# An encoder layer on one core: differential scores in one stacked fp32r pass, and another order of the first loads

**Profile.** How to read it: one execution, slowest core, us unless ns; L and a number is a source line. 1 busy time by engine, 2 the same in 40 slices (tenths; PEclk the granted TensorE clock), 3 DMA queues, 4 the chain that set the end, 5 groups by cost and what they waited for, 6 DMA issues and landing times.

```text
span 2054.6 us, 27752 instructions
## 1 busy us (share of the span) xinstructions
PE 1907.7 (93%) x8296; PEld 1262.9 (61%) x8297; DVE 1114.4 (54%) x1905; ACT 821.8 (40%) x1396; POOL 454.2 (22%) x395
## 2 busy tenths in 40 slices
PE   5999989997998999998898988999999999999992
PEld 3464647574465447886575446777777777777771
DVE  6794625235253225103332747777777777777774
ACT  3013424233244011115302124666666666666654
POOL 7300000101001221000003402334333343333340
PEclk9999999998999999999999998999999999999996
DMA  6210000000024002303202267999999999999975
GB/s 207 82 41 21 1 21 21 1 1 1 0 103 164 31 30 92 115 0 108 82 1 92 88 243 275 340 312 345 299 357 325 350 313 352 311 326 328 323 220 199
DMA packets 100731, 334.91 MB, mean 163 GB/s; under 512 B 20519, under 2 KB 50331, under 8 KB 75712
## 3 DMA queue, kind: packets, MB, share of 16 engines
q1 hardware_dynamic: 77632, 278.33, 36.3%
q0 software_dynamic: 21888, 51.58, 10.2%
q10 hardware_dynamic: 1152, 4.19, 0.5%
HBM read 301.38 MB, written 60.82 MB: 176 GB/s over the span
## 4 chain that ended last, share of the span: by engine, by line
PE 62%; DMA 23%; DVE 5%; ACT 4%; issue 4%; SPq 1%; POOLq 0%; POOL 0%; DVEq 0%; ACTq 0%
DMA acc<-arena,idx_out 22%; PE psum L854 14%; PE psum L1196 7%; PE psum L1008 5%; PE psum L1216 4%; PE psum L1055 4%; PE psum L910 4%; PE psum L883 3%; PE psum L942 3%; PE psum L1106 3%; PE psum L1044 3%; PE psum L827 3%; PE psum L1085 1%; PE psum L1099 1%; PE psum L1183 1%
## 5 line engine op out<-in xcount | busy, mean ns | idle before, releaser
L1963 DVE TENSOR_TENSOR gu_lo<-gu_w,gu_hi 128x1024 fp32r<-128x1024 f32 x296 | 343.1, 1221 | 146.0 <-ACT gu_hi L1509 146.0
L854 PE MATMUL psum<-arena 128*128 128x512 f32 (+1 forms) x640 | 284.8, 605 | 8.8 <-issue 3.2
L1509 ACT CAST gu_hi<-gu_w 128x1024 fp32r<-128x1024 f32 x296 | 288.9, 1059 | 7.5 <-issue 7.5
L1216 PE MATMUL psum<-arena 128*128 128x512 f32 x592 | 273.8, 605 | 1.2 <-ACT arena L1536 1.2
L1196 PE MATMUL psum<-gu_hi,xgT_hi 128*128 128x512 f32 x592 | 238.3, 403 | 1.1 <-DVE xgT_lo L1953 1.1
L1196 PE MATMUL psum<-gu_hi,xgT_lo 128*128 128x512 f32 x592 | 232.3, 392 | 0.0
L1196 PE MATMUL psum<-gu_lo,xgT_hi 128*128 128x512 f32 x592 | 231.9, 392 | 0.0
L854 PEld LDWEIGHTS psum<-arena 128*128 128x128 f32 (+1 forms) x640 | 121.1, 191 | 163.3 <-issue 159.1
L799 POOL DMA_INDIRECT acc<-arena,idx_out x74 | 130.3, 1761 | 394.7 <-DMA acc<-arena,idx_out 339.2
L1659 DVE TENSOR_REDUCE negm<-psum 128x1 f32<-128x256 f32 (+7 forms) x128 | 84.1, 672 | 187.9 <-PE psum L914 187.7
L1543 ACT COPY arena<-psum 128x1024 f32<-128x1024 f32 x74 | 75.1, 1015 | 258.3 <-PE psum L1216 200.8
(11 more groups left out here) (270 smaller groups left out, 2838.4 us busy)
## 6 DMA issues: line engine op xcount, KB each, us to landing
gu_w<-in_exp_wg SPq DMA_DIRECT2D x65, 1024.0 KB, 7.9
gu_w<-in_exp_wu SPq DMA_DIRECT2D x65, 1024.0 KB, 8.6
arena<-in_exp_wd SPq DMA_DIRECT2D x65, 1024.0 KB, 9.3
h_res<-arena SPq DMA_DIRECT2D x16, 512.0 KB, 2.6
arena<-h_res SPq DMA_DIRECT2D x16, 512.0 KB, 7.1
arena<-in_xkv SPq DMA_DIRECT2D x8, 1024.0 KB, 7.6
arena<-in_w_in SPq DMA_DIRECT2D x12, 512.0 KB, 6.1
arena<-in_x SPq DMA_DIRECT2D x8, 512.0 KB, 5.9
```

The lines of the kernel that those rows point to most:

```text
L854: mm = nc.tensor.matmul(dst[0:m, HALF * half:HALF * half + HALF], w[:, k, c0:c0 + m], hT[:, k, HALF * half:HALF * half + HALF], start=(k = ...
L1216: mm = nc.tensor.matmul(wide[1][:, HALF * c:HALF * c + HALF], hT_exp[:, b, k, :], wd_w[b][:, k, HALF * c:HALF * c + HALF], start=(k == 0), ...
L1509: nc.scalar.copy(gu_hi[b][:, q // 2, U * (q % 2):U * (q % 2) + U], gu_w[b][:, q // 2, U * (q % 2):U * (q % 2) + U]).then_inc(gu_rounded, 1)
L1963: nc.vector.tensor_tensor(gu_lo[b][:, q // 2, cols_q], gu_w[b][:, q // 2, cols_q], gu_hi[b][:, q // 2, cols_q].bitcast(F32), ALU.subtract) ...
```

**Old kernel.**

| | before |
|---|---|
| median of 3 executions | 2058.18 us (2057.16 to 2061.34) |
| profiled execution, its own time | 2056.42 us |
| span of its records | 2054.6 us |
| TensorE busy | 1907.7 us, 93% of the span |
| VectorE / ScalarE / GpSimd busy | 1114.4 / 821.8 / 454.2 us |
| window 180 to 240 us (group 0): PE / DVE / ACT busy | 58.54 / 44.64 / 31.42 us |
| window 260 to 330 us (group 1 with projections): PE / DVE / ACT busy | 63.90 / 19.05 / 17.97 us |
| 88 projection matmuls of 512 columns, fp32 | 75.80 us from 41.85 us on |
| one recorded matmul of 512 columns on rounded operands (line 1196, the experts) | 392 ns mean |

**Task.**

```python
q = aq.reshape(b, s, DIFF_HEADS, 2, DIFF_QK).transpose(3, 0, 2, 1, 4)   # 4 heads, 2 maps, 32
k = ak.reshape(b, s, DIFF_HEADS, 2, DIFF_QK).transpose(3, 0, 2, 1, 4)
scale = DIFF_QK ** -0.5
s1 = einsum('bhqd,bhkd->bhqk', q1b, k1) * scale      # per block of 128 queries
s2 = einsum('bhqd,bhkd->bhqk', q2b, k2) * scale
p1 = softmax(where(mask, s1, -inf)); p2 = softmax(where(mask, s2, -inf))
o = einsum('bhqk,bhkd->bhqd', p1 - lam * p2, v)      # mask: chunks of 64, causal
```

**Change tried.** Three things. The projected q and k of groups 0 and 1 are split into a rounded high part (fp32r, ScalarE) and a remainder (fp32r, VectorE), and GpSimd's queue starts 16 transfers for each of the four items that lay them out per head and map as four blocks of 32 rows: high, high, low, low for q, and high, low, high, low for k. One fp32r matmul of 128 rows then gives a map. The split buffers lie in the place of the norm's scale and bias rows (`gb`), so they wait for the last residual tile; one pair of buffers serves all four items, each waiting for the transfers of the one before. The parameter rows are started from ScalarE's queue. On SyncE's queue the first weights go ahead of input tiles 4 to 7, and `gb` comes after the third weights. Two memsets of 128x4096 on GpSimd go away.

```diff
+        qk_hi = nc.alloc_sbuf_tensor_at("qk_hi", [P, S], F32R, offset=gb_at)
+        qk_lo = nc.alloc_sbuf_tensor_at("qk_lo", [P, S], F32R, offset=gb_at + 4 * U)
+        QK_ORDER = [("q", 0), ("k", 0), ("q", 1), ("k", 1)]
+        SPREAD = 16 * 16
...
# SyncE: the parameter rows leave this queue; then
-            for n in range(N_W):
+            load_w(0)
+            for t in range(4, NT):
+                sp.dma_start(xnorm["in"][:, t, :], x_dram[t]).then_inc(x_loaded[t], 16)
+            for n in range(1, N_W):
                 load_w(n)
+            load_gb("ln_in_g", "ln_in_b")
...
# GpSimd
-            nc.gpsimd.memset(qkv0[:, 0:4 * U], 0.0).then_inc(q_zeroed, 1)
-            nc.gpsimd.memset(qkv1[:, 0:4 * U], 0.0).then_inc(q_zeroed, 1)
+            def spread(what):
+                pool.wait_ge(qk_split, QK_ORDER.index(what) + 1)
+                for n in range(4):
+                    for r in range(4):
+                        lower = (r >= 2) if what[0] == "q" else (r % 2 == 1)
+                        dst = diff_q[what[1]][32 * r:32 * r + 32, n, :] if what[0] == "q" \
+                            else diff_k[what[1]][n // 2][32 * r:32 * r + 32, n % 2, :]
+                        pool.dma_start(dst, (qk_lo if lower else qk_hi)[32 * n:32 * n + 32, :]).then_inc(qk_spread, 16)
+            for what in QK_ORDER:
+                spread(what)
...
# TensorE
+                if kind == "diff":
+                    pe.wait_ge(qk_spread, 2 * SPREAD * (group + 1))
-                        q, k = Q[slot][:, 2 * parity + m, :], K[slot][:, 0, :]
+                        q, k = diff_q[group][:, 2 * parity + m, :], diff_k[group][parity][:, m, :]
...
# ScalarE, in projected(what)
+                elif what in QK_ORDER:
+                    j = QK_ORDER.index(what)
+                    act.wait_ge(res_ready, NT)
+                    if j:
+                        act.wait_ge(qk_spread, SPREAD * j)
+                    nc.scalar.mul(qk_hi[:, :], src, 32 ** -0.5 if kind == "q" else 1.0).then_inc(qk_rounded, 1)
+                    act.wait_ge(qk_split, j + 1)
+                    act.sem_inc(wide_read, 1)
+                    return
-                    if group < 2:
-                        for m in range(4):
-                            last = nc.scalar.mul(Q[slot][32 * m:32 * m + 32, m, :], src[32 * m:32 * m + 32, :],
-                                                 32 ** -0.5)
...
# VectorE: the four remainders, after taps 28 and 37 and after the last tap
+            SPLIT_AFTER_TAP = (28, CONV_K + 6)
+            def split_scores(j):
+                what = QK_ORDER[j]
+                dve.wait_ge(qk_rounded, j + 1)
+                nc.vector.scalar_tensor_tensor(qk_lo[:, :], wide[item_of[what] % 2],
+                                               32 ** -0.5 if what[0] == "q" else 1.0, qk_hi[:, :].bitcast(F32),
+                                               ALU.mult, ALU.subtract).then_inc(qk_split, 1)
+                    if n in SPLIT_AFTER_TAP:
+                        split_scores(SPLIT_AFTER_TAP.index(n))
+            for j in range(len(SPLIT_AFTER_TAP), len(QK_ORDER)):
+                split_scores(j)
```

More of the change, by code:

```diff
@@ L195, in build @@
         w_ring = cut(N_W * W_SLOT).rearrange("p (n c) -> p n c", n=N_W)
+        gb_at = -(-nc.sbuf_base // 32) * 32
         gb = sb("gb", [P, 2 * U])
@@ L266, in build @@
         q_zeroed = sem("q_zeroed")
+        qk_rounded, qk_split, qk_spread = sem("qk_rounded"), sem("qk_split"), sem("qk_spread")
         dve_step = sem("dve_step")
@@ L354, in build @@
         SLOT_OF = {0: 0, 1: 1, 2: 0, 3: 1, 4: 0}
-        Q_ZEROED = {0: 1, 1: 2, 2: 3, 3: 4, 4: 5}
+        Q_ZEROED = {2: 1, 3: 2, 4: 3}
+        qk_hi = nc.alloc_sbuf_tensor_at("qk_hi", [P, S], F32R, offset=gb_at)
+        qk_lo = nc.alloc_sbuf_tensor_at("qk_lo", [P, S], F32R, offset=gb_at + 4 * U)
+        diff_q = [placed(f"diff_q{g}", (16 + 8 * g) * U, 4, S) for g in range(2)]
+        diff_k = [[placed(f"diff_k{g}{n}", ((20 + 8 * g, 12 + 2 * g)[n]) * U, 2, S) for n in range(2)]
+                  for g in range(2)]
+        QK_ORDER = [("q", 0), ("k", 0), ("q", 1), ("k", 1)]
+        SPREAD = 16 * 16
         Y_CHUNK = {"diff": 0, "swa": 4, "fox": 6}
@@ L494, in _ @@
                 sp.dma_start(xnorm["in"][:, t, :], x_dram[t]).then_inc(x_loaded[t], 16)
[L496 to L517, removed]
             def load_gb(g, b):
@@ L521, in load_gb @@
                 sp.dma_start(gb[:, U:2 * U], bcast(b, D)).then_inc(gb_loaded, 16)
-            load_gb("ln_in_g", "ln_in_b")
             def store_residual(ln):
@@ L1262, in ln_copy, with param_rows @@
                                      scale=cols[:, r[0] + k:r[0] + k + 1]).then_inc(pt_copied, 1)
+            def param_rows(row, src):
+                act.dma_start(rows[row:row + src.shape[0], 0:src.shape[1]], src).then_inc(rows_loaded, 16)
+            for r, g, b in ((0, "ln_in_g", "ln_in_b"), (16, "ln1_g", "ln1_b"), (32, "ln2_g", "ln2_b")):
+                for row, name in ((r, g), (r + 8, b)):
+                    src = ins[name]
+                    src = src.rearrange("(k p) -> k p", p=P) if len(src.shape) == 1 \
+                        else src.rearrange("o (k p) -> (o k) p", p=P)
+                    param_rows(row, src)
+            for row, name in ((R_CONVB, "conv_b"), (R_CLNG, "conv_ln_g"), (R_CLNB, "conv_ln_b")):
+                param_rows(row, ins[name].rearrange("o (k p) -> (o k) p", p=P))
+            for half in range(2):
+                act.dma_start(rows[R_SUBG:R_SUBG + 1, 64 * half:64 * half + 64],
+                             ins["diff_subln_g"]).then_inc(rows_loaded, 16)
+            for c in range(2):
+                param_rows(R_CONVW + CONV_K * c, ins["conv_w"][0, :, P * c:P * c + P])
             for t in range(3):
@@ L1269, in _ @@
             ln_root(0, 3)
+            for n, name in enumerate(("diff_lq1", "diff_lk1", "diff_lq2", "diff_lk2")):
+                act.dma_start(lamv[:, n, :], bcast(name, 32)).then_inc(params_loaded, 16)
+            act.dma_start(sink[:, :], bcast("swa_sink", 4)).then_inc(params_loaded, 16)
+            act.dma_start(foxb[:, :], bcast("fox_fb", 4)).then_inc(params_loaded, 16)
             for k in range(KD):
@@ L1290, in projected @@
                     last = nc.scalar.activation(sig[:, n, :], src, ACT.Sigmoid)
+                elif what in QK_ORDER:
[7 more added lines that the diff above has]
+                    return
                 elif kind == "q":
                     act.wait_ge(q_zeroed, Q_ZEROED[group])
-                    if group < 2:
-                        for m in range(4):
-                            last = nc.scalar.mul(Q[slot][32 * m:32 * m + 32, m, :], src[32 * m:32 * m + 32, :],
-                                                 32 ** -0.5)
[L1297 to L1301, removed]
+                    for p in range(2):
+                        m = p if group > 2 else (n - 2) + 2 * p
+                        last = nc.scalar.mul(Q[slot][64 * p:64 * p + 64, m, :], src[64 * p:64 * p + 64, :],
+                                             0.125)
                 elif kind == "k" and group > 2:
```

**Estimate beforehand.** It took the loop of maxima, exponentials and scaling to bound group 0 and TensorE to lead in group 1. Start -2.5, handover +3.5, group 1 -4 and group 0 -1 summed to -4 us: 2054 us, range 2046 to 2064.

**Outcome.**

| | before | after |
|---|---|---|
| median | 2058.37 us (9 runs) | 2063.57 us (9 runs) |
| profiled execution / its span | 2056.42 / 2054.6 us | 2066.82 / 2065.0 us |
| TensorE busy | 1907.7 us | 1883.2 us |
| window 180 to 240 us: PE / DVE / ACT busy, PEclk | 58.54 / 44.64 / 31.42, 0.97 | 45.77 / 44.04 / 30.34, 0.84 |
| window 240 to 330 us: PE busy, PEclk | 83.60, 1.00 | 77.92, 0.94 |

A forecast was written before the change was run, and what follows sets the result against it.

The forecast's parts named there:

- The start, 2.5 us gained: Ahead of the first projection: no 1.5 us wait for weights and a normalisation of 0.8 instead of 3.1 us, together about 2.5 us earlier.
- The taps end some 5 us later, still in time: VectorE's convolution taps before the attention: they would end some 5 us later, without delaying it.
- The strongest way against it: Each small transfer takes 1.2 us of GpSimd, spreads grow 6 us or more, the first step slips 12 us: 2063 us.
- The handover, 3.5 us lost: From projections to first maximum: split and transfers of q, then last k, about 4.5 us late, less 1 us from paired maxima.
- Group 0, 1 us gained: Attention steps of group 0: maxima, exponentials and scaling set the pace, so faster scores gain about 1 us, in the smallest tiles.
- Group 1, 4 us gained: Small attention steps between projections, where TensorE leads: scores of some 10 us save about 5, of which 4 is gained.

**Why the prediction was wrong.**

**The main cause.** The change is slower because its two parts meet. Putting the norm's scale and bias last made GpSimd's residual tiles end at 78 us instead of 69; four of VectorE's convolution taps beside them took 3.26 us instead of 1.28, 7.9 us more in all; the first split of q (the making of its remainder, placed behind those taps) came at 110.6 us, though q was rounded by 102.1; its transfers then ran into a weight load and took 17.3 us instead of 12.2; and because k uses the same buffers, its rounding waited until 129.2. TensorE stopped for 3.04 us, and its granted clock fell to 1.2 GHz for the next 6.8 us or so (0.53 from 131 to 138 us, 1.00 before). The projections, 2.9 us ahead at the start, were 3.4 us behind at 148.5 us: 6.3 us lost, more than the 5.2 us by which the medians differ. A second pair of buffers, which takes only the wait on the transfers away, gave a ratio to the kernel before of 0.9994 (0.9978 to 1.0010) instead of 1.0027 (1.0017 to 1.0037) and moved the first maximum from 179.1 to 172.2 us. Making the split six taps earlier, nothing else, removed the stop as well (first maximum 173.6, ratio 1.0012, with an interval that still overlaps that of the change). With the fp32r scores and the old load order the first maximum came 2.8 us later than before, with the new load order and fp32 scores 2.2 us earlier; together 6.0 us later, where the sum would be 0.6. In time the scores alone cost 0.05% (0.9992 to 1.0019, which may be nothing), the loads alone gave 0.23% (0.9959 to 0.9995), and together they cost 0.27%.

**The start, 2.5 us gained: right in size, the reasons only in part.** The first projected item was full 2.9 us earlier, and with the loads alone, memsets kept, the first maximum came 2.2 us earlier. The reasons given, a wait for weights and a normalisation beside a memset, both vanished, but they don't count alike. With the memsets gone and the old load order the normalisation took 0.81 us and the first item was full at 49.19 us, no earlier than before (49.03), as TensorE waited 4.2 us for weights; with the new order and the memsets kept it was full at 46.84, and with both at 46.16. So the order gave 2.2 us and the memsets 0.7 on top. Most of it isn't the wait itself: the first 16 projection matmuls took 7.10 us against 8.83, with a granted clock of 0.66 from 26 to 31 us before and 1.00 after.

**"The taps end some 5 us later, still in time": the step that failed.** They ended 11.9 us later (163.0 against 151.1 us), and what mattered was the split between them. The prediction checked the taps against the first attention step only. It had no term for the delay in between, when the first k waits for the buffers and its PSUM buffer holds up the v items. It also summed the load order and the scores as if independent. It had found GpSimd's memset slowing VectorE's normalisation, but didn't ask what moving the residual would do to the taps. The strongest way against it named a stall of the taps behind the second split and 2063 us, close to the 2063.57 measured. The stall was there (VectorE stood 5.8 us, the first maximum slipped 6 us, not 12), but its condition, 1.2 us of GpSimd for each transfer, was not: the issues took 0.49 us each, and the stall came from the late split and the shared DMA engines. That the time was met is luck in part.

**The handover, 3.5 us lost: about right in size when it stood alone.** With the old load order the first maximum came 2.8 us later than before. The transfers were put at 14 us, though 16 issues of 0.8 us and 3 us to land make 15.8; from the end of the split they took 12.2 to 12.9 us where nothing, or only at their end a weight load, ran beside them. In the change, the time from the start of the last two projections to the first maximum was 2.7 us longer (30.6 against 27.9). Most of that is the rounding and split of the last k themselves: with two pairs of buffers, where k waited for no transfer, it was still 1.9 us longer.

**Group 0, 1 us gained: right.** VectorE's and ScalarE's loop sets the pace. The scores' busy time was halved, from 39.0 to 19.1 us, and the group got shorter by 1.1 us, from 63.7 to 62.6; 1.0 of it lies in the steps of 128 and 256 columns, the smallest tiles, as forecast.

**Group 1, 4 us gained: wrong.** It got 1.8 us longer. The scores got cheaper by more than was forecast: their busy time in the group fell from 36.9 to 16.8 us. (The price of 0.39 us that the prediction took for a matmul on rounded operands is the length of one record, and such records overlap: in the kernel before they start 0.23 us apart, where 0.86 us is the distance in fp32.) But little of that is on the path. With every score issued twice the group took 121.8 us, and 122.3 with each once; at full clock in both, one pair of steps took 20.30 us with the scores twice and 19.88 with the scores once. The gain at full clock was small too: two pairs of steps took 19.88 us against 20.95 before and, with the split six taps earlier, 21.35 against 22.13. In the change only the first of these came through, 1.1 us; three other pairs got 0.9 to 1.2 us longer, and in each of them, or just ahead of it, the granted clock fell for 3.4 us, where the kernel before had full clock throughout: a projection took 15.45 us instead of 13.97. The pair that took 21.35 us at full clock took 23.0 with such a fall. So the half clock ate the small gain.

That a less busy TensorE brings the falls fits all seven traces. It stays likely and not shown, as there is one trace of each kernel and only the doubled scores changed TensorE's load alone. With fp32 scores (the kernel before, and the loads alone) the clock was low for 6.8 us at the start of the attention and then full to 372 us. In the four kernels with fp32r scores issued once it was low for 17.0 to 20.5 us at the start and fell three to six times more. With two pairs of buffers it was low for 20.5 us and fell three times more, and with the scores then doubled it was low for 10.2 us and fell twice more.

**What stays open.** Behind the attention the two traces drift apart by 6 us more in stages that the change doesn't touch. The kernel with two pairs of buffers lost 2.7 us there and the one with the loads alone gained 1, so no cause is read from it.

On the taps, the Trainium skill, SBUF — State Buffer, section "SBUF: two separate sides", says that VectorE and GpSimd share one port pair as an exclusive lock, also where the VectorE instruction has two SBUF inputs and GpSimd reads SBUF. Each tap here has two SBUF inputs and each residual operation reads SBUF, so by that rule the two would take turns. This trace comes near that: alone a tap took 1.28 us and a residual operation 2.35, 3.63 together, and beside each other a tap took 3.26 and an operation 2.80 to 3.33, with one tap started every 3.3 us. On the scores, the Trainium skill, FP8 and Floating Point Precision, section "TensorE Precision Notes", says that true fp32 takes four passes. The rows here come near that for the step from fp32 to one fp32r matmul: 512 columns took 0.86 us in fp32, and an fp32r score repeated right behind another 0.23 to 0.24 us, a factor of 3.6; the first of the two took 0.31.

**What to carry to other kernels.**

When work is given to a second queue through a buffer that is reused, follow the whole loop: producer, split, transfer, next producer, and the PSUM buffer that the waiting one still holds. Cost two parts of a change together if one moves the start of the other's work; here a load that "could come last" delayed a GpSimd stage, and that slowed the engine which had to feed the transfers. Halve an engine's work for gain only where another engine's wait row names it; a busy share of 98% (58.54 of 60 us), with the other engines waiting for it only in the smallest steps, was worth 1 us. And read a matmul's price from the distance between starts: the records overlap.

**What was not expected of the hardware.**

Sixteen transfers of 128 KB between places of SBUF, started by GpSimd, were issued in 8 us (0.49 us each) and had landed 12.2 us after the split; beside a weight load of 1.05 MB in 4160 packets, which took 42% of the DMA time to their 57% for 2.10 MB, it was 17.3 us. A stop of TensorE of 3.0 us brought half clock for about 6.8 us, so its whole price was 6 us. With the faster scores TensorE's fall to half clock at the start of the attention lasted 20.5 us instead of 6.8 (0.84 granted from 180 to 240 us, 0.97 before), and from 243 to 363 us, where it had full clock before, it fell four times for 3.4 us. And an fp32r score of 512 columns took 0.23 to 0.31 us from start to start; its record is 0.40 to 0.47 us long.
